# Attention slots in block pairs, later q pieces and four late modulation units

**Trace summary.** One profiled execution on the slowest core, in us unless ns is written; L12 is line 12 of the kernel. 1 busy time (PEld: TensorE's weight loads), 2 busy tenths in 40 slices (PEclk: granted clock), 3 DMA queues, 4 the chain that ended last, 5 costly groups with the idle time before them and its releaser, 6 DMA issues.

```text
span 1564.2 us, 32379 instructions; the slowest of 8 cores (1557.5 to 1564.2 us)
## 1 busy us (share of the span) xinstructions
PE 1433.9 (92%) x12052; PEld 856.0 (55%) x12052; DVE 618.4 (40%) x1525; ACT 460.7 (29%) x1012; POOL 151.5 (10%) x188
## 2 busy tenths in 40 slices
PE   1349799889899999999999999999999999999995
PEld 0128687567655886644444544444444444444584
DVE  0032476647764577220014323323313323313467
ACT  2354434445764587213210010010010010010044
POOL 1001033001000010100000000000000000000033
PEclk9999899989799999999999999999999999999998
DMA  9999999989994679994444444543543543545159
GB/s 196 238 163 165 165 173 175 156 139 165 163 167 94 146 134 260 203 144 81 83 80 76 87 82 67 96 81 60 101 81 58 98 81 64 91 80 128 28 69 162
DMA packets 107240, 190.81 MB, mean 122 GB/s; under 512 B 10400, under 2 KB 27664, under 8 KB 107088
## 3 DMA queue, kind: packets, MB, share of 16 engines
q0 software_dynamic: 79408, 151.53, 60.9%
q1 hardware_dynamic: 27680, 37.20, 8.3%
HBM read 315.02 MB, written 18.31 MB: 213 GB/s over the span
## 4 chain that ended last, share of the span: by engine, by line
PE 82%; DVE 5%; DMA 4%; ACT 3%; issue 3%; SPq 2%; another core or an unknown queue 0%; DVEq 0%; ACTq 0%; POOLq 0%
PE ps L1716 30%; PE ps L1728 30%; PE ps L1620 7%; PE ps L1391 5%; DMA XT<-xT 3%; PE ps L1493 2%; SPq L439 2%; PE ps L1468 2%; PE ps L1359 1%; DMA ring<-win_u 1%; DVE GV L705 1%; PE ps L1549 1%; DVE tmpa L649 1%; PE ps L1597 1%; DVE GO L747 1%
## 5 line engine op out<-in xcount | busy, mean ns | idle before, releaser
L1728 PE MATMUL ps<-HID,fring 128*128 128x512 bf16 (+3 forms) x3200 | 480.7, 311 | 0.0
L1728 PEld LDWEIGHTS ps<-HID,fring 128*128 128x128 bf16 x3200 | 251.7, 98 | 220.7
L1293 ACT ACTIVATE rl<-ps 128x512 f32<-128x512 f32 (+2 forms) x200 | 85.7, 458 | 659.6 <-PE ps L1716 659.3
L1716 PE MATMUL ps<-MTA,fring 128*128 128x512 bf16 (+2 forms) x1600 | 268.9, 311 | 1.7 <-ACT GU L1231 1.7
L1716 PE MATMUL ps<-GU,fring 128*128 128x512 bf16 (+2 forms) x1600 | 268.8, 311 | 0.0
L981 DVE TENSOR_TENSOR ACC<-ps,ACC 128x512 f32<-128x512 f32 (+2 forms) x352 | 173.4, 516 | 226.6 <-PE ps L1728 225.7
L927 DVE TENSOR_TENSOR HID<-rl 128x512 bf16<-128x512 f32 (+2 forms) x192 | 93.1, 512 | 349.6 <-ACT rl L1293 349.6
L1716 PEld LDWEIGHTS ps<-GU,fring 128*128 128x128 bf16 x1600 | 125.8, 98 | 114.7
L1716 PEld LDWEIGHTS ps<-MTA,fring 128*128 128x128 bf16 x1600 | 125.6, 98 | 114.9 <-issue 1.8
L561 POOL DMA_DIRECT2D fring<-wff_u x64 | 47.4, 741 | 740.1 <-PE ps L1728 361.9
L1391 PE MATMUL ps<-ring,HT 128*128 128x256 bf16 x720 | 86.1, 280 | 14.8 <-DMA ring<-win_u 10.4
(11 more groups left out here) (231 smaller groups left out, 1346.7 us busy)
## 6 DMA issues: line engine op xcount, KB each, us to landing
fring<-wff_u POOLq DMA_DIRECT2D x64, 1024.0 KB, 9.0
ring<-wada_u POOLq DMA_DIRECT2D x40, 1024.0 KB, 19.5
ring<-win_u POOLq DMA_DIRECT2D x12, 1024.0 KB, 20.6
ring<-wout_u POOLq DMA_DIRECT2D x10, 1024.0 KB, 18.5
XT<-xT SPq DMA_DIRECT2D x16, 608.0 KB, 37.1
fring<-wada_u POOLq DMA_DIRECT2D x8, 1024.0 KB, 9.0
xc<-xT SPq DMA_DIRECT2D x16, 256.0 KB, 5.1
xc<-xT SPq DMA_DIRECT2D x32, 128.0 KB, 7.3
```

Of the source, the lines that this page charges most:

```text
L1293: e.activation(rl[G % 2][:, 0:n], ps[FBANK[(1, G)]][:, 0:n], AF.Relu).then_inc(f1_a, 1)
L1716: i = e.matmul(ps[FBANK[(1, G)]][:, 0:n], w[:, kc, j % 2, :], tiles_of(MTA if kc < 8 else MTG, kc % 8, (o, n)), start=kc == 0, stop=kc == 15)
L1728: i = e.matmul(ps[FBANK[(2, G)]][:, 0:n], w[:, k8, (m % 4) * 128:(m % 4 + 1) * 128], HID[:, (g * 8 + k8) % 16, o:o + n], start=k8 == 0, st ...
```

**Starting point.**

| | us |
|---|---|
| time, median of 3 runs (lowest, highest) | 1564.97 (1561.51, 1603.27) |
| time of the profiled execution | 1565.83 |
| its span, slowest core (cores: 1557.5 to 1564.2) | 1564.2 |
| TensorE busy | 1433.9 (92%) |
| VectorE busy | 618.4 (40%) |
| ScalarE busy | 460.7 (29%) |
| granted TensorE clock, mean of that core | 0.983 |

**Computes.**

```python
def trunk_layer(x, c, attend, w_ada, b_ada, ...):
    sh_m, sc_m, gt_m, sh_f, sc_f, gt_f = adaln_params(c, w_ada, b_ada)   # silu(c) @ w_ada + b_ada
    h = rmsnorm(x, g_pre_mix) * (1 + sc_m) + sh_m
    q, k, v, gu, gv = jnp.split(h @ w_in, SPLITS, axis=-1)
    attn_out = attend(q, k, v)      # window 128, per-head bias and sink, blocks of 128 queries
    gmlp_out, v_rows = gmlp_spatial_gate(jax.nn.gelu(gu), jax.nn.gelu(gv), gmlp_w_s, gmlp_b_s, gmlp_v_gain)
    merged = jnp.concatenate([rmsnorm(attn_out, g_attn_out), rmsnorm(gmlp_out, g_gmlp_out)], axis=-1)
    x = x + gt_m * rmsnorm(merged @ w_out, g_post_mix)
    h = rmsnorm(x, g_pre_ff) * (1 + sc_f) + sh_f
    f = jnp.square(jax.nn.relu(h @ w_ff1)) @ w_ff2
    x = x + gt_f * rmsnorm(f, g_post_ff)
```

**Change tried.** The slots of the first four blocks go in block pairs: groups m = 0, 1 of each block, then m = 2, 3 of each block (before: m = 2 of all four, then m = 3). The 16 q pieces go in another order, over slots 0 to 20, with banks by a list; early slot buffers serve until slot 22, and the buffers of the attention's output lie elsewhere. ScalarE reads a q piece ahead of a slot's exponentials, and some gate work changes its place. Modulation units 26 to 35 stay in the ring; units 36 to 39 go to two buffers in the memory of the bias (LX) and are used in slots 35 to 38. Their loads are issued behind the ring's, and the two WX loads of the output projection behind them.

```diff
     Of = [sb("Of%d" % i, 16400 + 1024 * i, [1024]) for i in range(2)]
-    ON = [sb("ON%d" % i, 18448 + 512 * i, [1024], BF16) for i in range(2)]
-    SQO = sb("SQO", 19472, [1024], BF16)
+    ON = [sb("ON%d" % i, o, [1024], BF16) for i, o in enumerate((38472, 51408))]
+    SQO = sb("SQO", 51920, [1024], BF16)
     st4 = [sb("st4_%d" % i, 19984 + 16 * i, [16]) for i in range(4)]
-    ssa = [sb("ssa%d" % i, 20048 + 8 * i, [1]) for i in range(2)]
+    ssa = [sb("ssa%d" % i, 22256 + 8 * i, [1]) for i in range(2)]
     QS = sb("QS", 20064, [16, 32], BF16)
...
     WX = [sb("WX%d" % i, o, [UNITW], BF16) for i, o in enumerate((11792, 13840))]
+    LX = [sb("LX%d" % i, o, [UNITW], BF16) for i, o in enumerate((29392, 27344))]
     xc = [sb("xc%d" % i, o, [512]) for i, o in enumerate([16400 + 512 * i for i in range(7)] + [15888, 35536])]
...
     ADA_STEP = {7: 21, 11: 22, 13: 23, 16: 24, 19: 25}
-    ADA_SLOT = {2 + 5 * i_ // 3: 26 + i_ for i_ in range(12)}
-    ADA_SLOT.update({23: 38, 27: 39})
+    ADA_SLOT = {t_: 26 + i_ for i_, t_ in enumerate((2, 4, 6, 8, 11, 12, 14, 17, 19, 21))}
+    ADA_LATE = {35: (36, 6), 36: (37, 6), 37: (38, 1), 38: (39, 4)}
     T_WO = 22
     RINGU += [("i", 6), ("a", 19), ("i", 7), ("a", 20), ("i", 8), ("a", 21), ("i", 9), ("a", 22), ("a", 23), ("i", 10), ("a", 24), ("a", 25)]
-    RINGU += [("i", 11)] + [("a", n_) for n_ in range(26, 30)] + [("i", 12)] + [("a", n_) for n_ in range(30, 38)]
-    RINGU += [("o", 0), ("a", 38), ("o", 1), ("o", 2), ("a", 39)] + [("o", u_) for u_ in range(3, 8)]
+    RINGU += [("i", 11), ("i", 12)] + [("a", n_) for n_ in range(26, 36)] + [("o", u_) for u_ in range(8)]
...
         if kind == "i" and u > 8:
-            return {9: -7, 10: -1, 11: 7, 12: 15}[u]
+            return {9: -7, 10: -1, 11: 13, 12: 20}[u]
         if kind == "a" and u > 21:
...
     WOL = [(u_, HOME[pos_out(u_)], NTH[pos_out(u_)]) for u_ in range(8)]
-    WOL += [(2, 5, 1), (1, 6, 1)] + [(u_, WOL[7][1], WOL[7][2] + 1 + i_) for i_, u_ in enumerate((0, 7))]
+    WOL += [(2, 5, 3), (1, 6, 3)] + [(u_, WOL[7][1], WOL[7][2] + 1 + i_) for i_, u_ in enumerate((0, 7))]
     FSLOT = [(3600, 5648, 7696, 9744, -2048)[HOME[pos_out(u_)]] for u_ in range(3, 8)] + [20496, 50384]
...
     N_LO, N_V, G_FM = 30, 20, 70
-    QP = [(11 + i_ // 8, i_ % 2, ((0, 256), (256, 256), (512, 256), (768, 320))[i_ % 8 // 2]) for i_ in range(16)]
+    QP = [(w_, j_, o_) for o_, w_ in (((0, 256), 11), ((0, 256), 12), ((256, 256), 11), ((256, 256), 12), ((512, 256), 11),
+                                      ((768, 320), 11), ((512, 256), 12), ((768, 320), 12)) for j_ in range(2)]
+    QSLOT = [0, 1, 2, 3, 4, 5, 6, 7, 9, 10, 12, 13, 15, 16, 18, 20]
+    QBANK = [3, 5, 3, 7, 3, 6, 3, 6, 3, 6, 3, 6, 3, 3, 3, 3]
     NIN = G_FM + NFM + len(QP)
     UNIT_END = [N_LO + 5 * w + 5 for w in range(8)] + [G_FM + 1 + max(i for i, f in enumerate(FMG) if f[0] // 2 == w) for w in range(3)]
-    UNIT_END += [G_FM + NFM + 8, NIN]
+    UNIT_END += [G_FM + NFM + 12, NIN]
     GSTEP = [1, 4, 5, 8, 9, 11, 12, 14, 15]
-    def qp_bank(i):
-        return ps[6 if i % 2 == 1 and i >= 3 else 3]
-
-    SLOTS = [("p", i_ // 2, i_ % 2) for i_ in range(8)] + [("p", i_ % 4, 2 + i_ // 4) for i_ in range(8)]
+    def q_ready(qb, m):
+
+        o_ = ((0, 256), (256, 256), (512, 256), (768, 320))[qb // 2]
+        return G_FM + NFM - N_V + QP.index((9 + m, 1, o_)) + 1
+
+    SLOTS = [("p", i_ // 2, i_ % 2) for i_ in range(8)] + [("p", i_ // 2, 2 + i_ % 2) for i_ in range(8)]
     SLOTS += [("p", qb_, m_) for qb_ in range(4, 8) for m_ in range(4)] + [("s", i_, 0) for i_ in range(4)]
     def S2_of(t):
-        return S2E[t % 2] if t < 16 else S2[t % 2]
+        return S2E[t % 2] if t < T_WO else S2[t % 2]
     def Pb_of(t):
-        return PbE[t % 3] if t < 16 else Pb[t % 3]
+        return PbE[t % 3] if t < T_WO else Pb[t % 3]
     def PTs_of(t):
-        return PTsE[t % 2] if t < 16 else PTs[t % 2]
+        return PTsE[t % 2] if t < T_WO else PTs[t % 2]
     def st_of(t):
-        return st4E[t % 4] if t < 16 else st4[t % 4]
+        return st4E[t % 4] if t < T_WO else st4[t % 4]
     def Of_of(qb):
-        return OfE[qb] if qb < 4 else Of[qb % 2]
+        return OfE[qb] if qb < 4 else OfE[1] if qb == 4 else Of[qb % 2]
...
                 e.wait_ge(at_on, 8)
-            elif i == 4:
-                e.wait_ge(at_ot, 8)
             elif i == 7:
...
             load(pos)
+        for n in range(36, 40):
+            if n == 36:
+                e.wait_ge(at_mx, mx_before(NP))
+            elif n >= 38:
+                e.wait_ge(ada_mm, n - 1)
+            e.dma_start(out=LX[n % 2], in_=wada_d[ada_order[n]], max_dma_last_dim=4096).then_inc(ld_wx[n % 2], 16)
         for i in range(2):
+            e.wait_ge(ada_mm, 39 + i)
             if i == 0:
...
                 ada_evict(21, 7)
-            gate_norm(s_ - 1)
             gate(s_)
...
                 ada_evict(23, 7)
+            gate_norm(s_ - 1)
         ada_evict(24, 7)
             s2, st = S2_of(t), st_of(t)
-            if t == 16:
+            if t == T_WO:
                 e.wait_ge(in_mm, NIN)
...
             e.wait_ge(at_tr, t + 1)
+            if t == 0:
+                e.wait_ge(gm_gn, 9)
             if t >= 2:
...
             e.wait_ge(at_rc, t + 1)
-            if m == 0 and qb >= 6:
+            if m == 0 and qb == 7:
                 e.wait_ge(at_on, qb - 1)
...
                 e.wait_ge(ld_row, 32)
+                e.wait_ge(gm_tr, 9)
             if qb >= 2:
...
             if t in ADA_SLOT:
-                ada_evict(ADA_SLOT[t], 7 if t < T_WO else 6)
+                ada_evict(ADA_SLOT[t], 7)
+            if t in ADA_LATE:
+                ada_evict(*ADA_LATE[t])
         for part in range(2):
...
             i.then_inc(sm_g, 1)
+        ada_evict(*ADA_LATE[38])
         e.wait_ge(sm_ra, 1)
...
                 e.wait_ge(ld_bS, 64)
+            if i - 1 in GSTEP[2:]:
+                gate_copy(GSTEP.index(i - 1) - 2)
             e.wait_ge(in_mm, g + 1)
...
                 e.activation((KT, VT)[ci][:, o:o + n], bank[:, 0:n], AF.Identity).then_inc(in_ev, 1)
-            if i - 1 in GSTEP:
-                s_ = GSTEP.index(i - 1)
-                if s_ >= 2:
-                    gate_copy(s_ - 2)
-                if s_ < 8:
-                    gate_stat(s_)
+            if i - 1 in GSTEP[0:8]:
+                gate_stat(GSTEP.index(i - 1))
         gate_copy(7)
             e.wait_ge(wo_mm, it + 1)
+            if it == 2:
+                e.wait_ge(at_on, 5)
             if it >= 3:
...
             e.wait_ge(at_o, SLOTS.index(("p", qb, 3)) + 1)
-            if qb == 0:
-                e.wait_ge(in_mm, NIN)
             if qb >= 2:
...
             w_, j, (o, n) = QP[i]
-            idx, bank = 2 * (w_ - 9) + j, qp_bank(i)
+            idx, bank = 2 * (w_ - 9) + j, ps[QBANK[i]]
             e.wait_ge(in_mm, G_FM + NFM + i + 1)
...
                 out_evict(t - T_WO - 1)
+            if t - 1 in QSLOT:
+                q_evict(QSLOT.index(t - 1))
+            if t == 1:
+                gate_stat(8)
             if t < NS:
                 exps(t)
-            if 1 <= t <= 16:
-                q_evict(t - 1)
-            if t == 1:
-                gate_stat(8)
-            if t == 2:
+            if t == 4:
                 gate_copy(8)
...
         def ada_unit(n, bank):
-            w = unit(pos_ada(n)).rearrange("p (k j c) -> p k j c", k=16, j=2)
+            if n < 36:
+                w = unit(pos_ada(n))
+            else:
+                e.wait_ge(ld_wx[n % 2], 16 * (n // 2 - 17))
+                w = LX[n % 2]
+            w = w.rearrange("p (k j c) -> p k j c", k=16, j=2)
             if 2 <= n < 16:
...
             w = unit(pos_in(w_)).rearrange("p (k j c) -> p k j c", k=16, j=2)
-            if i == 3:
+            if i == 1:
+                e.wait_ge(gm_go, 9)
+            elif i == 3:
+                e.wait_ge(ada_ev, 27)
+            elif i == 5:
                 e.wait_ge(gm_cp, 9)
-            elif i >= 1:
-                e.wait_ge(in_ev, G_FM + NFM - N_V + (i if i < 3 else i - 1))
+            elif i >= 2:
+                e.wait_ge(in_ev, G_FM + NFM - N_V + max(q_ for q_ in range(i) if QBANK[q_] == QBANK[i]) + 1)
             for kc in range(16):
-                x = e.matmul(qp_bank(i)[:, 0:n], w[:, kc, j, :], HT[:, kc, o:o + n], start=kc == 0, stop=kc == 15)
+                x = e.matmul(ps[QBANK[i]][:, 0:n], w[:, kc, j, :], HT[:, kc, o:o + n], start=kc == 0, stop=kc == 15)
             x.then_inc(in_mm, 1)
...
             if m >= 2:
-                e.wait_ge(in_ev, G_FM + NFM - N_V + 8 * (m - 2) + 2 * (qb // 2) + 2)
+                e.wait_ge(in_ev, q_ready(qb, m))
             for k, s_ in enumerate(HEADS):
...
                     e.wait_ge(vz_v, 2)
+                    e.wait_ge(in_ev, G_FM + NFM - N_V + 2)
                 for s_ in range(4):
...
             if qb == 0:
-                e.wait_ge(in_ev, NIN - N_V)
```

(30 more changed lines are left out.)

**Forecast.** No engine is full from 330 to 425 us; TensorE's idle and lowered clock, 26 us at most, lie on the path. Gains of 5 and 8 us less 2 make 11, less 1 of stall, net 10: 1555 us, range 1547 to 1564.

**After the run.** About level: a run takes 0.4% less time than it did.

The changed kernel took 1557.23 us (median of 7 runs), the kernel before 1564.82 us beside it: 0.996 of it, interval 0.9943 to 0.9978, some 6 us. Timed once more on another chip it was 0.9971 (0.9951 to 0.9991). Disturbed runs, with one die's cores at a lower clock, are left out of the ratios.

A forecast was written before the change was run, and what follows sets the result against it.

The forecast's parts named there:

- 11 us from the slots: Attention slots, 330 to 425 us: 5 us won at the start, 8 at the end, 2 given back in the middle.
- The late units: Four late modulation units: loads landing 9.0 us after issue against about 10 us of work between, 1 us of stall.
- worst case: Late loads take 19.5 us under traffic; third and fourth stall TensorE some 14 us, clock 3 us more; ends near 1572 us.
- The start of the slots: First 20 us of the slots: piece 1's own bank and earlier read-out win 5 us of idle and clock.
- 2 us given back in the middle: Middle slots lose pieces, and VectorE and the DMA rings (share 1.08) come near the limit: 2 us lost.
- The bare slots: Last 30 us of the 330 to 425 us window: four pieces of 1.9 us moved into slots 16 to 20; 8 us won.
- VectorE is near its limit there: Bare stretch can't shrink to its TensorE work: VectorE is busy 24.7 of its 30 us, about 2.6 us a slot.
- The block-pair order: Slots before the output projection: it spreads the four output transposes, whose waits were 3.0 and 1.3 us.

**Why the prediction was right, and where its sum was wrong.**

The forecast was 1555 us, a gain of 10 us; the kernel took 1557.23 us and gained some 6. The main cause of the gain is that TensorE stands still less in two stretches, and runs at half clock for less time in the second (13.7 to 27.3 us a core between 320 and 425 us before, 3.4 to 13.7 us after): 5.6 us by the order of the gate work among the input projection's columns (65.0 to 59.4 us; with that order alone put back, 65.0 again), and 8.2 us in the attention slots before the output projection (89.2 to 81.0 us), of which about 1.7 us are two modulation units that now run later. Half of these 13.8 us was handed back where the four late modulation units run: 6.9 us. The forecast had 11 us from the slots less 1 us for the late units. That it came near was luck: 5.6 us that it had left out stood against 5.9 us of stall and half clock that it had not expected.

- **The late units, put at 1 us of stall: this term failed.** It was sized with 9.0 us from issue to landing, the median of loads in the feed-forward stretch, against about 10 us of work between. The work was as forecast, 10.7 us on the slowest core, and the third load, too, took no more than 8.5 to 11.1 us. But the fourth was issued while the third was still under way in the same queue, for another 3.2 us on that core, and beside SyncE's loads of x, with the DMA share at 1.01 from 480 to 492 us: it took 15.2 us. The wait was 2.4 to 5.6 us in every core, and the half clock behind it reached into the groups that follow. In a run with only two late units, loaded together as soon as the bias was done with, and the other two back in the ring, no core waited, and the stretch with the first 16 groups of the output projection and that of the next 32 fell from 92.2 and 43.3 to 88.1 and 41.5 us, against 87.1 and 41.5 before the change. So 5.9 of the 6.9 us came from how the late loads were issued, and 1.0 us is left for what moved there. The forecast's own worst case, 14 us of stall and 3 us of clock, had the mechanism right and the size too large; its 14 us don't follow from the 19.5 us a load that it names either, with which the third unit would wait 9.5 us and the fourth, whose load is issued one slot later, hardly longer (an estimate). The Trainium skill says in "DMA: Bandwidth & Descriptors", section "Queues, rings and completion order", that each engine takes turns between the queues that have work, packet by packet. The trace agrees in that the fourth load still took 12.0 us once the third had landed, beside the other queue's loads, where the loads of the feed-forward stretch took 9.0 us; a run with the other queue silent was not made, and how the excess divides between the two neighbours is not shown.
- **The gate work: left out, 5.6 us.** The forecast said nothing of it. The diff moved one call of VectorE behind the next product and one copy of ScalarE ahead of an eviction; the trace of before has the cost in plain sight, 4.5 us of TensorE's waits for these two engines, in the stretch ahead of the one that the forecast looked at.
- **The start of the slots, put at 5 us: the mechanism right, the size too small.** With the first pieces' shared bank and the read-out behind the exponentials put back, the two waits at the start returned at 2.2 and 2.3 us and the clock was 0.83 over the first 20 us again; slot 4 began 19.1 instead of 11.6 us after the first q piece, 7.5 us later.
- **2 us given back in the middle: too little.** Of those 7.5 us only 3.2 were left at slot 16, or 1.1 in a second profile of the changed kernel on another chip: 4 to 6 us went in between. There the changed kernel has waits that the run with the start put back has in no core: up to 2.4 us in the middle of a q piece, with no releaser named, in five cores of each profile, and in the second profile 3.7 to 3.9 us for a ring load, in three. On the slowest core of the first the clock, full before, was at half from 346.5 to 360.1 us right behind the first kind. Why an earlier start meets them is argued, not shown: with the DMA share at 1.07 there, loads may not land earlier though the slots begin earlier.
- **The bare slots, the last ones before the output projection, put at 8 us: too much.** The forecast moved four pieces of 1.9 us into slots 16 to 20; by the diff it is three, in slots 16, 18 and 20. With all pieces back in slots 0 to 15 the stretch took 85.5 us, so the spread is worth 2.5 to 4.5 us. That VectorE is near its limit there is borne out: it is busy 18.05 of the last 19 us. The block-pair order, named as a part of this gain, showed none in the stretch's median (80.6 us with the order of before); in the kernel's time it is not settled.
- **The slots as a whole.** The stretch won 8.2 us, 6.2 in the second profile, against the 11 forecast. The start put back cost it 3.6 to 5.6 us, a part of which is no matter of the start: the read-out behind the exponentials also lengthened a wait between the last pieces from 1.4 to 3.0 us.

**What to carry to other kernels.**

Read every stretch in which the diff changes an order, not only the one that its title names: an in-order engine that waits for a statistic ahead of work that is due holds up those who wait for that work, and moving one call of VectorE behind the product and one copy of ScalarE ahead of an eviction was worth 5.6 us here. Size a load by landings in the stretch where it will run, with everything that will be under way there, the load before it in the same queue included; chain loads through one buffer only if the work between them is longer than that landing, and otherwise issue them together and early, as in the run with only two late units, where no core waited. And check how much of a stretch's gain is left some stretches on: here 7.5 us won by slot 4 were 1 to 3 us by slot 16.

**What the runs showed of the hardware that was not expected.**

In the middle of one q piece, after the first of its 16 matmuls, TensorE stood still with no releaser in the profile (the changed kernel, core 1):

```profile
343.37 0.27 PE L1516 MATMUL ps<-HT,ring 128*128 128x256 bf16 x1
...
345.88 2.86 PE L1516 MATMUL ps<-HT,ring 128*128 128x256 bf16 x15 [2.23 <-issue]
```

Such a wait, 0.8 to 2.4 us near 345 us, was in five of eight cores in the first profile and, of 1.6 to 2.4 us, in five in the second. In the kernel before it was 1.0 us at most, near 358 us, in three cores; with the first pieces' shared bank and the read-out behind the exponentials put back, no core had it. The granted clock on this core was 0.5 from 346.5 to 360.1 us right behind it. So it goes with the earlier start of the slots, but what TensorE waits for is open; no run here isolates it.

In all these traces the granted clock is either 1.0 or 0.5, 2.4 or 1.2 GHz. The Trainium skill says in "TensorE: Matmul & The Clock Gate", Part 1, that the gate halves the rate by how busy the engine has been; the trace agrees, since each half-clock stretch at the fourth late unit began while TensorE stood idle for its load. On core 6 it stood idle for 2.4 us there, and was at half clock for 6.8 us.
